# Router products of the odd output stage moved to a later turn, behind half an output product

**Profile.** How to read it: one execution, slowest core, us unless ns; L and a number is a source line. 1 busy time by engine, 2 the same in 40 slices (tenths; PEclk the granted TensorE clock), 3 DMA queues, 4 the chain that set the end, 5 groups by cost and what they waited for, 6 DMA issues and landing times. The chain is left out here.

```text
span 2839.4 us, 31675 instructions
## 1 busy us (share of the span) xinstructions
PE 2382.1 (84%) x10611; PEld 1765.4 (62%) x10612; DVE 1509.5 (53%) x2070; ACT 955.2 (34%) x1254; POOL 746.7 (26%) x719
## 2 busy tenths in 40 slices
PE   5399979989896559999996596994998875999997
PEld 0178845556564148888885474773665654888775
DVE  2245554344342345765563447984775226676774
ACT  1122234333332034544451331112553113454642
POOL 0233313541111013433332124220321431222221
PEclk9999979999898679999998798997999986999998
DMA  9311143454331968878773544344773326778882
GB/s 384 129 38 57 42 130 123 135 160 130 97 85 45 413 235 289 272 262 298 252 226 98 179 149 123 100 119 129 207 183 90 109 80 241 272 252 309 303 287 58
DMA packets 302926, 503.15 MB, mean 177 GB/s; under 512 B 113643, under 2 KB 158433, under 8 KB 296672
## 3 DMA queue, kind: packets, MB, share of 16 engines
q1 hardware_dynamic: 177744, 381.91, 38.8%
q0 software_dynamic: 26176, 81.38, 10.2%
q10 hardware_dynamic: 98896, 38.45, 5.3%
HBM read 423.45 MB, written 101.81 MB: 185 GB/s over the span
## 5 line engine op out<-in xcount | busy, mean ns | idle before, releaser
L2738 DVE TENSOR_TENSOR ex_gu_lo<-mw_gu,ex_gu_hi 128x2048 fp32r<-128x2048 f32 x128 | 287.3, 2287 | 89.6 <-ACT ex_gu_hi L2684 86.6
L2684 ACT ACTIVATE ex_gu_hi<-mw_gu 128x2048 fp32r<-128x2048 f32 x128 | 237.6, 1910 | 133.2 <-PEq L102 125.6
L1711 PE MATMUL at_ps_o<-at_pT,at_v_one 128*128 128x512 f32 x336 | 176.8, 607 | 9.8 <-ACT at_total L1492 9.4
L2820 PE MATMUL ex_ps_g<-ex_gu_hi,ex_xT_hi 128*128 128x512 f32 x408 | 170.0, 417 | 14.5 <-DVE ex_xT_lo L2738 9.7
L2820 PE MATMUL ex_ps_y<-ex_d_hi,ex_hT_hi 128*128 128x512 f32 x408 | 166.4, 408 | 8.6 <-DVE ex_d_lo L2738 7.2
L1480 ACT ACTIVATE at_pT<-at_ps_s 128x512 f32<-128x512 f32 x168 | 99.5, 594 | 209.8 <-PE at_ps_s L1704 209.5
L2820 PE MATMUL ex_ps_g<-ex_gu_hi,ex_xT_lo 128*128 128x512 f32 x408 | 164.8, 404 | 0.0
L2820 PE MATMUL ex_ps_g<-ex_gu_lo,ex_xT_hi 128*128 128x512 f32 x408 | 164.8, 404 | 0.0
L2820 PE MATMUL ex_ps_y<-ex_d_hi,ex_hT_lo 128*128 128x512 f32 x408 | 162.2, 398 | 0.0
L2820 PE MATMUL ex_ps_y<-ex_d_lo,ex_hT_hi 128*128 128x512 f32 x408 | 162.0, 397 | 0.0
L2820 PE MATMUL ex_ps_u<-ex_gu_hi,ex_xT_lo 128*128 128x512 f32 x408 | 161.1, 395 | 0.0
(11 more groups left out here) (497 smaller groups left out, 5793.1 us busy)
## 6 DMA issues: line engine op xcount, KB each, us to landing
mw_gu<-in_moe_w_gate SPq DMA_DIRECT2D x32, 2048.0 KB, 11.4
mw_gu<-in_moe_w_up SPq DMA_DIRECT2D x32, 2048.0 KB, 20.0
mw_d<-in_moe_w_down SPq DMA_DIRECT2D x32, 2048.0 KB, 10.6
mod_mod_w<-in_ada_w SPq DMA_DIRECT2D x24, 1024.0 KB, 10.9
ro_mod_w<-in_ada_w SPq DMA_DIRECT2D x24, 1024.0 KB, 19.4
edge_d<-rows_d ACTq DMA_DIRECT2D x64, 160.0 KB, 2.8
cw_w_hi<-hT_d SPq DMA_DIRECT2D x20, 512.0 KB, 5.4
at_skew<-in_k_skew POOLq DMA_DIRECT2D x32, 240.0 KB, 4.8
```

The costliest lines, as they stand in the source:

```text
L1711: nc.tensor.matmul(ps_o[:, :], v_one[:, kt, g:g + 2, :].rearrange("p a d -> p (a d)"), pT[u % 3][:, :], start=(u == plan.first[i, g]), sto ...
L2684: nc.scalar.activation(dst, src, ACT.Copy).then_inc(sem, 1)
L2738: sub = lambda dst, a, b, sem: nc.vector.tensor_tensor(dst, a, as_f32(b), ALU.subtract).then_inc(sem, 1)
L2820: mm = nc.tensor.matmul(out, a[:, c, :], b[:, c, cols], start=(c == 0 and j == 0), stop=(c == chunks - 1 and j == 2))
```

**Old kernel.**

- time, median of 3 runs: 2842.38 us (2842.27 to 2843.78)
- profiled execution, its own time: 2841.47 us
- its span: 2839.4 us
- mean granted TensorE clock of the span: 0.92
- busy share PE / DVE / ACT / POOL: 84% / 53% / 34% / 26%
- first output product of the odd output stage starts: 2183.7 us
- last router product of it starts: 2334.4 us

**Reference program.**

```python
m_lat = jnp.concatenate([c_lat, d_lat], axis=-1)          # 1024 tokens x 1024
x_lat = x_lat + g1 * (m_lat @ w_out)
h2_lat = rms_norm(x_lat, norm2_g[l]) * (1.0 + sc2) + sh2
...
f_lat = moe_ffn(h2_lat.reshape(b * s, d), router_w, ...)  # its first line: aff = sigmoid(h @ router_w), 16 experts
```

**Change tried.**

`scores` of a tile moves from the end of the next turn to the turn after it, behind the first half of the output product and in front of `route`. `turn` and the copies of the logits move a turn back as well; the copy out of `ps_r` leaves `spread` and becomes a function of its own, which also waits for the transpose that read `lT` last. Behind the loop the order is written out anew.

```diff
@@ vector
-                    dve.wait_ge(S["router_full"], i + 1)
+
+                def copy_logits(i):
+                    dve.wait_ge(S["router_full"], i + 1)
+                    if i:
+                        dve.wait_ge(S["router_turned"], i)
                     nc.vector.tensor_copy(lT[:, :], ps_r[0:NE, :]).then_inc(S["router_copied"], 1)
...
+                    if i >= 3:
+                        keep_logits(i - 3)
                     if i >= 2:
-                        keep_logits(i - 2)
+                        copy_logits(i - 2)
                     if i:
                         spread(i - 1)
...
+                keep_logits(LT - 3)
+                copy_logits(LT - 2)
+                spread(LT - 1)
                 keep_logits(LT - 2)
-                spread(LT - 1)
+                copy_logits(LT - 1)
                 keep_logits(LT - 1)
@@ tensor
                         mm.then_inc(S["g_full"], 1)
+                        if i >= 3 and not half:
+                            turn(i - 3)
+                        if i >= 2 and not half:
+                            scores(i - 2)
                         if i and not half:
                             route(i - 1)
-                        if i >= 2 and not half:
-                            turn(i - 2)
-                    if i:
-                        scores(i - 1)
+                turn(LT - 3)
+                scores(LT - 2)
                 route(LT - 1)
                 turn(LT - 2)
                 scores(LT - 1)
```

**Estimate beforehand.** TensorE sets the pace in the odd output stage, with a wait in every turn. Six turns give 13 us and the tail 1.6, about 14.5 us off 2842.4: 2828 us predicted, range 2821 to 2835 us.

**Outcome.** The edit saved 0.68% of the run time.

| | before | after |
|---|---|---|
| time, median | 2842.32 us (2839.45 to 2843.78, 4 runs) | 2821.22 us (2818.75 to 2823.88, 4 runs) |
| ratio, 95% interval | | 0.9932 (0.992 to 0.9944) |
| profiled execution, its span | 2841.47, 2839.4 us | 2819.43, 2816.2 us |
| mean granted clock, odd output stage | 0.87 | 0.95 |
| first output product of the stage to its last logits | 2183.7 to 2335.4: 151.7 us | 2180.7 to 2314.0: 133.3 us |

The kernel is faster by 21.1 us in the medians, and by 19.3 us (15.9 to 22.7) by the ratio. The stage that was changed is 18.4 us shorter in the profile: 15.1 in its six full turns, 2.2 in its tail, 1.0 in its head. The rest of the 23.2 us between the two spans lies in code that is the same: 3.0 us ahead of the stage and 1.8 behind it.

What follows compares the result with a forecast made beforehand.

Steps and rivals of the forecast that it cites:

- The wait leaves the gap between two tiles: Odd output stage, from turn 2 on: no wait between two tiles, so 2272.26 - 2267.49 = 4.8 us leave the gap.
- The transposes' wait for h sets the new turn: Odd output stage: h ready about 8.1 us after the product's end, TensorE arriving at 7.0 to 8.2 us.
- The turn of 14.8 us: Odd output stage: 8.2 + 1.0 (transposes) + 5.5 + 0.1 against a mean of 17.0; 2.2 us less, six times: 13 us.
- The tail: End of the odd output stage: the earlier mean square gives 1.6 us.
- The clock: Router products behind the first half product: about 1.3 us if the granted clock stays up, 2.5 us if not.
- The forecast's way to lose: Output products: denser matmuls lower the granted clock, 5.5 us more in six turns, 33 us, about 2861 us; slower: chance 0.02.

**Why the prediction was right.**

**Outcome.** Forecast were 2828 us, range 2821 to 2835, for 2842.4 before. Measured were 2821.2 us, just inside the range, and 2820.6, just below it, when the changed kernel was run again: faster as forecast, by 21.1 and 17.8 us in the medians where 14.5 were forecast. That the first value fell inside the range by 0.2 us is luck. The main cause is that the router products left the gap between two tiles, where TensorE sat idle for 2.15 us in each turn until their operands were there, and went into the time in which it waits for h, where they cost nothing; the pause that is left is 0.80 us. TensorE's turn (one tile's work) fell from 17.0 to 14.5 us on average, 15.1 us in six turns of the profile's 18.4 in the stage: about 9 us by the order of the work, and about 6 because the granted clock, which had fallen to 0.50 behind the long pause in four of six turns, stayed at 1.00.

**The wait leaves the gap between two tiles: right.** The forecast was that the router products would find their operands ready from turn 2 on. The wait for the low half of the transposed tile went from 16.5 us in eight places to 2.3 us in two.

**The transposes' wait for h sets the new turn: right.** Forecast were h at 8.1 us behind the product's end and TensorE at 7.0 to 8.2. The trace has the router products done at 7.1 us, h at 8.05 and the transposes at 8.1. TensorE's waits for h grew from 7.3 us in two places to 12.1 us in eight. With 1.73 us of DVE work that nobody reads ahead of the mean square, the turn at full clock grew by 1.72 us.

**The turn of 14.8 us: right in kind, the term mis-sized.** The sum took the late end of TensorE's arrival (8.2 us), 1.0 us for the transposes and 5.6 for the half product and its start; the trace has 8.1, 0.85 and 5.55, in all 14.50. That is 1.8 us in six turns, and the six turns gained 15.1 us where 13 were forecast. The tail was forecast 1.6 us shorter from the earlier mean square and was 2.2 (1.9 when run again; 2.2 with only the logit copy moved in the old order). These two terms were short by 2.7 us in the first profile and 2.2 in the second; the stage as a whole gained 18.4 and 17.0 us. The 1.0 us in the head of the stage, with the clock at 0.88 instead of 0.83, is not of the change: run again, it was absent.

**The clock: the step whose share the prediction did not see.** It let the router products take 1.3 us "if the clock stays up" and 2.5 us if not, and compared with a mean turn of 17.0 us, without saying that this mean holds two kinds of turn. Turns at a granted clock of 1.00 took 16.0 us, those at 0.90 17.5. So about 1.0 of the 2.2 us a turn that it forecast was the clock coming back, which it had assumed, by taking the transposes and the half product at full pace, and not argued; that this came true in every turn was luck. With 34 small matmuls on ready operands put into the pause of the old order and nothing else changed, every turn ran at 1.00, the loop was 6.7 us shorter, and the kernel took 2830.3 us against 2841.0. So of the loop's 15.1 us 6.1 to 6.7 are the clock and 8.4 to 9.0 the order.

**The earlier h and the new place work together.** The router products in their new place, but h held back to where it came in the slowest turns of the old order: 2840.5 us against 2841.0. The earlier h in the old order: 2840.7 us, one run, no turn shorter. Both together: 2821. With one of them TensorE meets a pause of about 2.15 to 2.5 us in each turn, at one place or the other; with both it is 0.8 us. In the change the one brings the other, since DVE's copy of the logits, which stands ahead of the mean square, no longer waits for router products of the same turn. What the new place would bring with h held back less is not shown. Even the place within the half turn matters: with the router products behind the transposes instead of in front of them TensorE paused 2.46 us, the clock fell in four of six turns, and the kernel took 2839.5 us, as without the change. With that pause filled it took 2830.9 us, against 2838.4 for the kernel before on that chip.

**The forecast's way to lose: it did not happen.** It was that denser matmuls would pull the granted clock down within the output products, for 2861 us. In the changed kernel all six turns, with less idle time than before, ran at 1.00, and so did the denser ones with fillers; in the six turns of each kernel the clock fell only where a pause of more than 2 us stood in the turn. Ahead of those turns, in the head of the stage, the changed kernel has a pause of 3.17 us; behind it the transposes ran at 1.00 (1.09 us), and the clock fell to 0.50 only at 2205.5, for the first matmuls of the output product, which started 0.43 us apart. So it did fall there once, but this fall also stands behind a pause. The Trainium skill, "TensorE: Matmul & The Clock Gate", section "A second HAM failure mode: psum-queue depth-cycling", tells of a kernel whose clock swings between its two levels because TensorE idles for short times between groups of matmuls. The traces here agree: with a pause of about 2.15 to 2.5 us in each turn, turns at 1.00 and at 0.90 stand side by side; with the pause filled or cut to 0.80 us all are at 1.00.

**What stays open.** Why a pause of the same length brings the clock down in one turn and not in the next. And the rest of the first comparison: the profile's 3.0 us ahead of the stage and 1.8 behind it lie in unchanged code. The kernel before ranged from 2835.0 to 2847.7 us over 23 runs, so scatter can account for it, but the intervals don't show that it does.

**What to carry to other kernels.**

Work whose operands are long ready should stand in front of the wait that a turn cannot avoid, not behind it: there it cost nothing here and shortened the pause by about 1.65 us (2.46 to 0.80), and TensorE's clock stayed up. Before crediting a reordering, split the turns by granted clock; a mean over two kinds of turn hides where the gain lies, and a filler in the pause prices the clock by itself. Where a loop has two chains of nearly equal length, shortening one can show nothing until the other is shortened too: the earlier h did nothing in the old order.

**What the runs showed of the hardware.**

- Matmuls whose result nobody uses, 2.2 us of them in each of seven pauses of 2.15 us, made the kernel faster: 2830.3 against 2841.0 us, ratio 0.9963 (0.9949 to 0.9976).
- With a pause of 2.1 to 2.9 us in each turn the granted clock fell to 0.50 (1.2 GHz) in 16 of the 24 full turns of four kernels, for the work behind the pause: transposes 1.97 against 1.09 us, 24 router products about 2.5 against 1.4 us. A turn lost about 1.5 us by it, once 2.8 us (19.06 against 16.22). With pauses of 0.8 to 1.05 us it was 1.00 (2.4 GHz) in all six turns of the changed kernel, and in all six when it was run again.
